# Second layer: memory's queries as second of four query blocks, first steps of the pairs of heads between the query tiles

### What does this kernel compute?

```python
def layer(x, w_q_b, w_kv_shared, mem, w_mem_kv, w_o):       # second layer of second_block
    kv = jnp.einsum('bsd,de->bse', x, w_kv_shared)
    k = apply_partial_rope(kv[..., :768].reshape(1, 256, 12, 64), cos, sin)   # first 16 of 64 dims
    v = kv[..., 768:]
    proj = jnp.einsum('bsd,de->bse', x, w_q_b)               # 1024 -> 768 + 256
    q = apply_partial_rope(proj[..., :768].reshape(1, 256, 12, 64), cos, sin)
    q_mem = proj[..., 768:]
    main = causal_attention(q, k, v)                         # one block of 256 keys: softmax(q k / 8) v
    mem_kv = jnp.einsum('bmd,de->bme', mem, w_mem_kv)
    mem_out = memory_cross_attention(q_mem, mem_k, mem_v)    # 4 heads, 256 keys, no mask
    mix = jnp.einsum('bse,ed->bsd', jnp.concatenate([main, mem_out], -1), w_o)
    x = layer_norm(alpha * x + mix, ln1_g, ln1_b)
    x = layer_norm(alpha * x + moe_swiglu(x, ...), ln2_g, ln2_b)   # top 2 of 8 experts
```

### What was edited?

The weight blocks of the four query projections are used in the order qx0, qm, qx1, qx2 in place of qx0, qx1, qx2, qm. Between the tiles of qx1 and qx2 (tiles 2, 3, 4, 5) each engine runs the first five steps of `pairs`: two after tile 2 and one after each of tiles 3, 4 and 5. VectorE's rotary of tiles 2 and 3 stands before step 3, and that of tiles 4 and 5 behind step 4, before step 5. ScalarE drains tiles 4 and 5 before and after step 3. The swap transfers are queued at other weight blocks, and the mark "tokens", for which the first expert weights wait, is set after tile 5.

```diff
--- before.py
+++ after.py
@@ -380,8 +380,10 @@
     weigh_rows("dd", A["w_down_dense_2"][0], 22)
     weigh("kx", A["w_kv_shared_2"], 0, 768)
     weigh("vx", A["w_kv_shared_2"], 768, 768)
-    weigh("qx", A["w_q_b_2"][0], 0, 768)
+    W.add(("qx", 0), [(whole, source(A["w_q_b_2"][0], 0, 8, 0, 256))], (8, 256))
     weigh(("qm", 1), A["w_q_b_2"][0], 768, 256)
+    for g in (1, 2):
+        W.add(("qx", g), [(whole, source(A["w_q_b_2"][0], 0, 8, 256 * g, 256))], (8, 256))
     weigh_rows(("o", 1), A["w_o_2"][1], 8)
     first_expert = len(W.blocks)
     weigh_experts(W)
@@ -2790,20 +2792,24 @@
     def xb0(k):
         return [("x", "b0", k)]
 
+    WOVEN = {2: 2, 3: 1, 4: 1, 5: 1}
+
     def pe_layer1(q):
         pe_opening(q, [("kx", r, "kx") for r in range(2)], X, 0, SEQ, xb0)
         pe_linear(q, "kx", 2, "kx", X, 0, SEQ, xb0)
         for r in range(3):
             for c in range(2):
                 pe_tokens(q, "vx", r, "vx", X, xb0, c)
-        for r in range(3):
-            pe_linear(q, "qx", r, "qx", X, 0, SEQ, xb0)
+        pe_linear(q, "qx", 0, "qx", X, 0, SEQ, xb0)
         pe_linear(q, ("qm", 1), 0, ("qm", 1), X, 0, SEQ, xb0)
-        q.mark("tokens")
         pairs = pe_pairs(q, moba)
-        advance(pairs, 2)
+        for r in (1, 2):
+            for j in pe_tiles(q, "qx", r, "qx", X, 0, SEQ, xb0):
+                if j == 5:
+                    q.mark("tokens")
+                advance(pairs, WOVEN[j])
         items = len(moba.items)
-        advance(pairs, items + 3)
+        advance(pairs, items + 5 - sum(WOVEN.values()))
         last = row_banks(1, 1)
         rows = pe_rows(q, ("o", 1), 8, "o1", mix2, lambda k: paired("moba", k), lambda c: lambda k: [("mix2", "moba", k - k % 2, c)])
         next(rows)
@@ -2898,16 +2904,20 @@
             act_keep(q, "kx", 2 * r, kx)
         for r in range(3):
             act_high(q, W.at["vx", r] + 2)
-        for r in range(3):
-            act_high(q, W.at["qx", r] + 2)
-            if r == 0:
-                q.wait_ge(("roped", "kx", 5))
-            for j in (2 * r, 2 * r + 1):
-                act_scaled(q, "qx", j, qx)
+        act_high(q, W.at["qx", 0] + 2)
+        q.wait_ge(("roped", "kx", 5))
+        for j in (0, 1):
+            act_scaled(q, "qx", j, qx)
         act_high(q, W.at[("qm", 1), 0] + 2)
         for j in range(2):
             act_scaled(q, ("qm", 1), j, qm)
-        finish(act_pairs(q, moba))
+        pairs = act_pairs(q, moba)
+        for r in (1, 2):
+            act_high(q, W.at["qx", r] + 2)
+            for j in (2 * r, 2 * r + 1):
+                act_scaled(q, "qx", j, qx)
+                advance(pairs, WOVEN[j])
+        finish(pairs)
         for hf, k0, nk in row_blocks(("o", 1), 8):
             act_high(q, W.at[("o", 1), hf, k0] + 2)
         act_root_ahead(q)
@@ -2959,17 +2969,20 @@
                 q.e.tensor_copy(vx4[:, c, 4 * r:4 * r + 4, 0:64], B("vx", 2 * r + c)[:, 0:256].rearrange("p (h d) -> p h d", d=64)).then_inc(*q.did(("vx", 2 * r + c)))
                 B.drop(("vx", 2 * r + c), ("vx", 2 * r + c))
             dve_rope_two(q, ROPE_K, r)
-        for r in range(3):
-            dve_low(q, W.at["qx", r] + 2)
-            if r:
-                dve_rope_two(q, ROPE_Q, r - 1)
-            else:
-                next(rest)
+        dve_low(q, W.at["qx", 0] + 2)
+        next(rest)
         dve_low(q, W.at[("qm", 1), 0] + 2)
         next(rest)
+        dve_rope_two(q, ROPE_Q, 0)
+        pairs = dve_pairs(q, moba)
+        dve_low(q, W.at["qx", 1] + 2)
+        advance(pairs, WOVEN[2])
+        advance(pairs, WOVEN[3])
+        dve_low(q, W.at["qx", 2] + 2)
+        dve_rope_two(q, ROPE_Q, 1)
+        advance(pairs, WOVEN[4])
         next(rest, None)
-        pairs = dve_pairs(q, moba)
-        advance(pairs, 2)
+        advance(pairs, WOVEN[5])
         dve_rope_two(q, ROPE_Q, 2)
         finish(pairs)
         for hf, k0, nk in row_blocks(("o", 1), 8):
@@ -3828,8 +3841,8 @@
             elif i in range(W.at["kx", 0] + NRAW - 1, W.at["kx", 2] + NRAW):
                 r = i - W.at["kx", 0] - NRAW + 1
                 sp_swap_two(q, "kx", kx, r, ("kx", 2 * r), ("kx", 2 * r + 1))
-            elif i in range(W.at["qx", 0] + NRAW - 1, W.at["qx", 2] + NRAW):
-                r = i - W.at["qx", 0] - NRAW + 1
+            elif i in (W.at["qx", 0] + NRAW - 1, W.at["qx", 1] + NRAW - 2, first_expert - 1):
+                r = (W.at["qx", 0] + NRAW - 1, W.at["qx", 1] + NRAW - 2, first_expert - 1).index(i)
                 sp_swap_two(q, "qx", qx, r, ("raw", "qx", 2 * r), ("raw", "qx", 2 * r + 1))
             elif i == first_expert + NBIG - 1:
                 sp_moe_gains(q)
```

### What does the profiler show before the change?

One profiled execution on the slowest core, in us unless ns is written; L12 is line 12 of the kernel. 1 busy time (PEld: TensorE's weight loads), 2 busy tenths in 40 slices (PEclk: granted clock), 3 DMA queues, 4 the chain that ended last, 5 costly groups with the idle time before them and its releaser, 6 DMA issues.

```text
span 1764.0 us, 26448 instructions
## 1 busy us (share of the span) xinstructions
PE 1739.1 (99%) x11201; PEld 1564.4 (89%) x11201; DVE 1361.6 (77%) x1586; ACT 1074.7 (61%) x1200; POOL 185.9 (11%) x191
## 2 busy tenths in 40 slices
PE   9999999999999999999999999999999999999997
PEld 8999999999989999998998888888888888888885
DVE  6895488677664767655687899888889898989897
ACT  7654455465644354443446777777777676767774
POOL 1454160000000100000030202100000000000110
PEclk9999999999999999999999999999999999999998
DMA  9332464656656655565462699999998999899993
GB/s 290 120 110 71 118 191 128 220 186 190 196 182 203 196 174 168 187 228 183 132 229 103 237 375 331 411 388 408 374 386 338 402 379 390 334 390 362 391 409 141
DMA packets 179542, 452.11 MB, mean 256 GB/s; under 512 B 11813, under 2 KB 119816, under 8 KB 145496
## 3 DMA queue, kind: packets, MB, share of 16 engines
q1 hardware_dynamic: 176424, 440.37, 69.1%
q0 software_dynamic: 2992, 9.98, 1.5%
HBM read 442.14 MB, written 5.79 MB: 254 GB/s over the span
## 4 chain that ended last, share of the span: by engine, by line
PE 89%; DVE 6%; ACT 3%; DMA 1%; issue 1%; SPq 0%; DVEq 0%; ACTq 0%
PE bank L449 27%; PE bank L451 26%; PE bank L450 26%; DVE ring_r L439 3%; ACT hi_ring L424 1%; DMA ring<-in_expert_blocks 1%; PE bank L3279 1%; PE bank L2545 1%; PE bank L1371 1%; PE bank L1363 1%; DVE arena L946 1%; PE bank L1855 1%; PE bank L2526 0%; DVE arena_r L508 0%; PE bank L2175 0%
## 5 line engine op out<-in xcount | busy, mean ns | idle before, releaser
L439 DVE TENSOR_TENSOR ring_r<-ring,hi_ring 128x2048 fp32r<-128x2048 f32 x401 | 906.0, 2286 | 260.7 <-ACT hi_ring L424 260.4
L424 ACT CAST hi_ring<-ring 128x2048 fp32r<-128x2048 f32 (+1 forms) x404 | 758.0, 1904 | 138.9 <-PE bank L451 126.8
L449 PE MATMUL bank<-hi_ring,arena_r 128*128 128x512 f32 (+1 forms) x1526 | 570.2, 374 | 2.9 <-DVE ring_r L439 2.2
L450 PE MATMUL bank<-ring_r,arena_r 128*128 128x512 f32 (+2 forms) x1534 | 566.3, 369 | 0.0
L451 PE MATMUL bank<-hi_ring,arena_r 128*128 128x512 f32 (+1 forms) x1526 | 564.9, 370 | 0.0
L449 PE MATMUL bank<-ring_r,hi_ring 128*128 128x256 f32 (+1 forms) x1400 | 398.0, 284 | 0.1
L451 PE MATMUL bank<-ring_r 128*128 128x256 f32 (+1 forms) x1400 | 392.8, 281 | 0.0
L450 PE MATMUL bank<-ring_r,hi_ring 128*128 128x256 f32 (+1 forms) x1400 | 392.6, 280 | 0.0
L449 PEld LDWEIGHTS bank<-hi_ring,arena_r 128*128 128x128 f32 x1526 | 286.9, 188 | 55.8 <-DVE ring_r L439 6.4
L451 PEld LDWEIGHTS bank<-hi_ring,arena_r 128*128 128x128 f32 x1526 | 286.8, 188 | 50.5
L450 PEld LDWEIGHTS bank<-ring_r,arena_r 128*128 128x128 f32 (+1 forms) x1534 | 287.9, 188 | 48.4
(11 more groups left out here) (444 smaller groups left out, 1579.5 us busy)
## 6 DMA issues: line engine op xcount, KB each, us to landing
ring<-in_expert_blocks SPq DMA_DIRECT2D x264, 1024.0 KB, 6.2
ring<-in_w_in SPq DMA_DIRECT2D x31, 1024.0 KB, 5.5
ring<-in_w_gu_dense SPq DMA_DIRECT2D x22, 1024.0 KB, 5.1
ring<-in_w_up SPq DMA_DIRECT2D x16, 1024.0 KB, 5.4
ring<-in_w_down SPq DMA_DIRECT2D x16, 1024.0 KB, 5.0
ring<-in_w_in_a SPq DMA_DIRECT2D x10, 1024.0 KB, 5.7
ring<-in_w_down_dense SPq DMA_DIRECT2D x10, 1024.0 KB, 5.0
ring<-in_w_o SPq DMA_DIRECT2D x8, 1024.0 KB, 5.1
```

Source lines behind the costliest of these rows:

```text
L424: q.e.copy(hi_ring[:, b:b + m], ring[:, a:a + m]).then_inc(*q.did(("hi", of.tag, i)))
L439: q.e.tensor_tensor(ring_r[:, a:a + m], ring[:, a:a + m], hi_ring[:, b:b + m].bitcast(F32), ALU.subtract).then_inc(*q.did(("lo", of.tag, i)))
L449: q.e.matmul(ps, a[0], b[0], start=first, stop=False)
L450: q.e.matmul(ps, a[0], b[1], start=False, stop=False)
```

### What were the times without the change?

| | |
|---|---|
| median of 3 runs | 1768.95 us (1768.05 to 1769.07) |
| the profiled execution's own time | 1765.84 us |
| its span | 1764.0 us |
| PE busy (matmul) | 1739.1 us, 99% |
| DVE busy | 1361.6 us, 77% |
| ACT busy | 1074.7 us, 61% |
| POOL busy | 185.9 us, 11% |
| mean granted clock of PE | 0.995 |
| chain that ended last | PE 89%, DVE 6%, ACT 3%, DMA 1%, issue 1% |

### What was expected?

PE was taken to bound the kernel, 99% busy. The late tile 5 chain, set against the 4.5 us gain, netted +3.9 us; a lowered clock might add 0.5 to 1, giving 1773.3 us, range 1768.0 to 1777.0.

### Did it help?

About level: a run takes 0.42% more time than it did.

The kernel after takes 1776.88 us (median of 6 runs, 1774.16 to 1779.79), the kernel before in the same comparison 1769.01 us (6 runs, 1767.0 to 1771.94). The ratio is 1.0042, 95% interval 1.0029 to 1.0055: slower by 5.1 to 9.7 us. The profiled execution of after spans 1774.8 us against 1764.0.

What follows compares the result with a forecast made beforehand.

Steps and rivals of the forecast that it cites:

- a chain of waits through engines that each work in program order: Woven pair steps: VectorE's rotary delays step 3's maximum, then ScalarE's drain of tile 5, its swap and step 5; nets +3.9 us.
- one gap of some 6 us: Before the third value products: PE has nothing left for some 6 us, starting them at about 935.9 instead of 932.00.
- The term that was mis-sized: After PE's idle gap: idle PE may again lower the clock for a while, costing +0.5 to 1 us.
- The gain that was set against it: Start of the pairs: waits and low clock vanish if hidden under projection tiles, gaining 4.5 us.
- if nothing was held: Woven steps: ScalarE and VectorE not held by each other, 4.5 us gained, 1764.5 us; faster by over 0.2% had 0.14.
- The 2.6 us of idle time: PE after the last projection tile: waits for first exponentials, before first value products and once between, about 2.6 us idle.
- the low clock's price: Start of the pairs in the kernel before: clock at 0.50 of full speed, costing about 1.9 us.
- What it dismissed: Expert weight transfers: start some 9 us later, with slack; later steps and the final product stay as they are.

### Why was the prediction right, and where it was short?

The forecast was slower, 1773.3 us with a range of 1768.0 to 1777.0. Measured were 1776.88 us against 1769.01: slower by 7.4 us by the ratio (5.1 to 9.7), where 4.3 were forecast. Direction and mechanism held; the size fell short, mostly in one term, and that the measured time lies within the range, by 0.1 us, is partly luck.

**The main cause: a chain of waits through engines that each work in program order.** (A step is one turn of the pipeline of pairs of heads; step 3 is the fourth.) The low part of a weight block and the rotary of query tiles 2 and 3 stand on VectorE before the maximum of step 3; ScalarE, waiting for that maximum (5.10 us), can't drain tile 5, which PE had finished; tile 5's swap and cosine then hold VectorE's next rotary, which stands before the maximum of step 5; and PE waits 2.26 and 3.32 us where before it waited 0.78, 0.65 and 0.55. The prediction worked this out, with one gap of some 6 us in place of two that make 5.6, and came to 3.9 us more until PE starts the third value products; the trace shows 4.1 (24.05 us behind the fifth drain of a query tile, an event that both kernels reach with the same work done, in place of 19.92). With the second rotary alone moved behind step 8, and everything else as in the changed kernel, the ratio fell from 1.0042 to 1.0011, 5.5 of 7.4 us. With all holds removed and PE's weaving the same, it fell to 0.9991, 9 us below the changed kernel. So the weaving does no harm; the places of the rotary and of the drain do. Of the two holds the rotary before step 5 weighs most: moving only VectorE's work before step 3 gave back about 1 us (1.0037; up to 3 by its interval, and 4.8 in its one trace), draining tile 5 earlier about 3 (1.0025).

**The term that was mis-sized is the clock's.** The prediction said that idle PE may lower the clock for a while, 0.5 to 1 us. In the trace the clock stood at 0.50, the 1.2 GHz level, from about 932 to after 948, though PE waited for almost nothing from 938 on, and the way from the third value products to the output projection took 24.02 us in place of 19.63: 4.4 us. With products nobody reads put into PE's two idle stretches (1.70 us of the first stayed idle), the clock stayed at 1.00 and that way took 19.64 us. The prediction gives no working for its 0.5 to 1 us; the kernel before had about 3.4 us of low clock behind its short waits, the changed one 17. How large this term is in the other executions stays open: the traced one had the lowest mean clock of the six (0.989 against 0.9915 in the median), but about 7 us more of low clock than the kernel before had at 220 to 234 us, which have nothing to do with the change; and the filled kernel's time, 1.0035, lies below the changed one's by less than the intervals.

The Trainium skill, "TensorE: Matmul & The Clock Gate", section "What's actually happening", says that "the default state is throttled, and activity releases the throttle". This trace agrees on the two levels, 0.50 and 1.00; but work on PE did not release the low clock for long: PE was busy for the whole of every window of 2 us from 938 to 948, and the clock stood at 0.50 in all of them.

**The gain that was set against it was too large.** The prediction valued the hidden waits and the low clock of the kernel before at 4.5 us (2.6 idle, 1.9 clock), and gave the time as 1764.5 if nothing was held. With nothing held the kernel gained 3.1 us up to the third value products and 2.4 up to the output projection in the trace, and 1.6 in time (interval -0.4 to 3.5). The 2.6 us of idle time were too many: the three waits that could be hidden make 2.0 us; with a fourth of 0.68 us, behind the third value products, the sum is 2.7, and that one stayed (0.52 us with nothing held), with another of 0.50 us beside it. The projection tiles between the steps took some 2.9 us in place of 2.7 (tile 4 from 919.39 to 922.33 in the changed kernel). And the low clock's price was 1.6 us up to the third value products and 1.2 up to the output projection when the waits of the kernel before were filled, net of what the filling overran; the times of that kernel, 0.9998 with an interval of 0.9985 to 1.0011, show no gain.

**What it dismissed stayed harmless.** The expert weights' transfers started at 932.6 in place of 920.2; from the output projection on the two traces keep their distance to the end (10.8 us apart at 951.63 against 962.41, and in the spans).

### What carries over to other kernels?

When steps of one pipeline are woven between those of another, list for each engine what now stands ahead of each step, and follow the value with the longest way (drain, transfer, cosine, rotary): put its drain first on the engine that drains, and its consumer as late as its reader allows on the engine that consumes. A stall of a few microseconds on TensorE should be priced with the slow clock that may follow it (here 4.4 us in the trace behind 4.1 us of stall), and two traces should be compared from a common event just ahead of the change, as executions of one kernel differ by microseconds earlier on.

### What did the runs show of the hardware?

The low clock outlasts its cause. With the last rotary moved late, PE's only long wait was 2.26 us, and yet the clock stayed at 0.50 for some 13 us of nearly unbroken work; PE and one window of that kernel:

```profile
925.91 1.08 PE L2547 MATMUL bank<-consts,arena 128*128 128x65 f32 x8 [2.26 <-ACT arena L2576]
...
934.42 1.81 PE L2547 MATMUL bank<-consts,arena 128*128 128x65 f32 x8
```

```profile
938.00:940.00 2.00, 2.00 (x10) 1.25 (x9) 0.20 (x1) 0.61 (x2) 0.00 (x0) 0.50 1.02 430
```

In the kernel before, three waits of 0.55 to 0.78 us within 5 us were followed by about 3.4 us of it. The length did not follow the idle time: with tile 5 drained earlier one wait of 2.26 us was followed by about 17 us of low clock, with only VectorE's work before step 3 moved one of 3.50 us by about 7, and one of 1.70 us, in the kernel with filled waits, by none. What sets the length wasn't tried.

VectorE and POOL slow each other when both read two operands from SBUF (the arena and the weight rings). Two sine products took VectorE 1.83 us beside POOL's cosine in the changed kernel (925.10 above), and 0.75 us with POOL idle (935.25, with the last rotary moved late). POOL's two cosines took 3.57 us there, beside VectorE's low part and sine, and 1.41 us with the last rotary moved late (at 930.17), where VectorE worked mostly on operands in banks. VectorE's sine products with POOL idle:

```profile
935.25 0.75 DVE L1632 TENSOR_TENSOR arena<-arena,consts 128x256 f32<-128x256 f32 x2
```

The Trainium skill, "SBUF — State Buffer", section "SBUF: two separate sides", tells of a port pair that the two share: whichever starts first, an operation of VectorE with two inputs in SBUF or one of GpSimd that reads SBUF, has it for the whole instruction, and the other waits. These durations agree with that; which of the two held the pair isn't shown by them.
